# Another order for the small projections around the last two gate tiles

## The edit

The list of units has y2 and gl0 later and the gates of tiles 8 and 9 first, directly behind the gates of tile 7: this is the order in which weights are loaded and split. A second list, TURN, is the order in which TensorE takes them: gl1, gates 8, ga0, gates 9, then scores with y2, gl0 and ga1 between them. DONE translates a unit's place in the first list into its place in the second for every wait on `unit_done`. The raw buffers in u_raw and uc_hl join the ring from ga0 on. ScalarE and VectorE split gl0 while they work at tiles 8 and 9, and y2 leaves PSUM behind the first exponentials.

```diff
--- before.py
+++ after.py
@@ -70,9 +70,9 @@
 UNITS = [("u", 0), ("u", 1)] + OWN_UNITS[:4]
 for _s in range(2, KR):
     UNITS += [("u", _s)] + OWN_UNITS[2 * _s:2 * _s + 2] + [("gate", _s - 2)]
-UNITS += [("y2", 0), ("y2", 1), ("gl0", 0), ("gl0", 1), ("gate", KR - 2), ("gl0", 2), ("gl0", 3), ("gate", KR - 1)]
-for _name in ("gl1", "ga0", "ga1"):
-    UNITS += [(_name, i) for i in range(4)]
+UNITS += [("gate", KR - 2), ("gate", KR - 1)]
+for _name, _n in (("gl1", 4), ("ga0", 4), ("y2", 2), ("gl0", 4), ("ga1", 4)):
+    UNITS += [(_name, i) for i in range(_n)]
 UNITS += [("lru", k) for k in range(KR)]
 UNITS += [(name, i) for name in ("attn0", "attn1") for i in range(4)]
 UNITS += [("out", k) for k in range(KD)]
@@ -83,6 +83,13 @@
     if _b:
         UNITS += [("down", 2 * _b - 2), ("down", 2 * _b - 1)]
 U = {unit: n for n, unit in enumerate(UNITS)}
+
+
+
+TURN = [unit for unit in UNITS if unit not in (("gate", KR - 2), ("gate", KR - 1))]
+TURN.insert(TURN.index(("gl1", 3)) + 1, ("gate", KR - 2))
+TURN.insert(TURN.index(("ga0", 3)) + 1, ("gate", KR - 1))
+DONE = [TURN.index(unit) + 1 for unit in UNITS]
 N_UNITS = len(UNITS)
 
 
@@ -98,18 +105,18 @@
 LO_AT = {s: [U["u", s + 1] + i for i in (1, 2, 3, 4)] for s in range(2, KR - 1)}
 LO_AT[0] = [U["v", 1] + 1] + 3 * [U["u", 2] + 1]
 LO_AT[1] = [U["q0", 0] + 1] + 2 * [U["q0", 1] + 1] + [U["gate", 0] + 1]
-LO_AT[KR - 1] = [U["y2", 0] + 1, U["y2", 1] + 1, U["gl0", 0] + 1, U["gl0", 1] + 1]
+LO_AT[KR - 1] = [U["gate", KR - 2] + 1] + 3 * [U["gate", KR - 1] + 1]
 HI_AT = {s: LO_AT[s][1:] + [LO_AT[s + 1][0]] for s in range(KR - 1)}
-HI_AT[KR - 1] = LO_AT[KR - 1][1:] + [U["gate", KR - 2] + 1]
-
-BANK_OF = {"q0": 6, "q1": 7, "y0": 6, "y1": 7, "y2": 6, "gl0": 7, "gl1": 6, "ga0": 7, "ga1": 6}
-DVE_OUT = ["k", "gl0", "gl1", "ga0", "ga1"]
+HI_AT[KR - 1] = 4 * [U["gate", KR - 1] + 1]
+
+BANK_OF = {"q0": 6, "q1": 7, "y0": 6, "y1": 7, "gl1": 6, "ga0": 7, "y2": 6, "gl0": 7, "ga1": 6}
+DVE_OUT = ["k", "gl1", "ga0", "gl0", "ga1"]
 
 RAW, SPLIT = 3, 5
 B_RAW, B_SPLIT = 3, 1
 F_RAW, F_SPLIT = 11, 8
 F_RAW_ORDER = [0, 1, 4, 5, 6, 7, 8, 9, 10, 2, 3]
-N_B_RAW, N_B_SPLIT = U["gl0", 1], U["ga0", 2]
+N_B_RAW, N_B_SPLIT = U["ga0", 0], U["ga1", 0]
 XS, SQ = 5, 4
 OWN_T, KEY_T = W // OWN - 1, W // OWN
 
@@ -132,7 +139,7 @@
 LAST_OWN_SPLIT = max(n for n, (name, _) in enumerate(UNITS) if name in BANK_OF and n not in FULL)
 RING = [n - sum(m in ONCE for m in range(n)) for n in range(N_UNITS + 1)]
 RAW_SLOT = [RAW + B_RAW + F_RAW + ONCE[n] if n in ONCE else
-            ring(RING[n], RAW, RING[N_B_RAW], [None, RAW, None, None, RAW + 1, RAW + 2], RING[N_FFN], F_RAW)
+            ring(RING[n], RAW, RING[N_B_RAW], [RAW, None, RAW + 1, RAW + 2, None, None], RING[N_FFN], F_RAW)
             for n in range(N_UNITS)]
 SPLIT_SLOT = [None if n in FULL else ring(SPLITS[n], SPLIT, SPLITS[N_B_SPLIT], [SPLIT] + SPLIT * [None],
                                           SPLITS[N_FFN], F_SPLIT) for n in range(N_UNITS)]
@@ -330,10 +337,10 @@
 
         def done(*unit):
 
-            return U[unit] + 1
+            return DONE[U[unit]]
 
         def block_done(name):
-            return max(n for (what, _), n in U.items() if what == name) + 1
+            return max(DONE[n] for (what, _), n in U.items() if what == name)
 
         def banks(b, n=2):
 
@@ -354,16 +361,17 @@
                 name, i = UNITS[n]
                 last = before(n, RAW_SLOT)
                 if last in FULL:
-                    sync.wait_ge(unit_done, last + 1)
+                    sync.wait_ge(unit_done, DONE[last])
                 elif last is not None:
                     sync.wait_ge(w_lo_made, SPLITS[last + 1])
                 elif n >= N_FFN:
                     sync.wait_ge(unit_done, done("lru", KR - 1))
                     if n - N_FFN >= F_RAW - 2:
                         sync.wait_ge(w_lo_made, SPLITS[N_FFN])
-                        sync.wait_ge(unit_done, max(FULL) + 1)
+                        sync.wait_ge(unit_done, DONE[max(FULL)])
                 elif n in ONCE:
-                    sync.wait_ge(*((unit_done, LAST_OWN_SPLIT + 1) if ONCE[n] < ONCE_X else (h_kept, KR)))
+                    sync.wait_ge(*((unit_done, done("u", KR - 1)) if ONCE[n] < 2 else
+                                   (unit_done, DONE[LAST_OWN_SPLIT]) if ONCE[n] < ONCE_X else (h_kept, KR)))
                 elif RAW_SLOT[n] == RAW:
                     sync.wait_ge(taps, 3 * KR)
                 elif RAW_SLOT[n] > RAW:
@@ -690,39 +698,34 @@
                 gates(s - 2)
             pe.wait_ge(x_tok_made, KD)
             pe.wait_ge(act_out, 3)
+            for i in range(4):
+                own_unit("gl1", i)
+            turn_queries()
+            gates(KR - 2)
+            pe.wait_ge(act_out, 4)
+            for i in range(4):
+                own_unit("ga0", i)
+            gates(KR - 1)
+            scores(0)
+            pe.wait_ge(dve_out, 2)
             for i in range(2):
                 own_unit("y2", i)
-            turn_queries()
-            pe.wait_ge(act_out, 4)
+            scores(1)
+            pe.wait_ge(dve_out, 3)
             for i in range(2):
                 own_unit("gl0", i)
-            gates(KR - 2)
+            scores(2)
             for i in range(2, 4):
                 own_unit("gl0", i)
-            gates(KR - 1)
-
-            scores(0)
+            scores(3)
             pe.wait_ge(act_out, 5)
             for i in range(2):
-                own_unit("gl1", i)
-            scores(1)
-            for i in range(2, 4):
-                own_unit("gl1", i)
-            scores(2)
-            pe.wait_ge(dve_out, 2)
-            for i in range(2):
-                own_unit("ga0", i)
-            scores(3)
+                own_unit("ga1", i)
             turn_probs(0)
             for i in range(2, 4):
-                own_unit("ga0", i)
-            pe.wait_ge(dve_out, 3)
-            for i in range(2):
                 own_unit("ga1", i)
             turn_probs(1)
             turn_y(0, 8)
-            for i in range(2, 4):
-                own_unit("ga1", i)
             turn_probs(2)
             weigh_values(0)
             turn_y(8, 2)
@@ -778,7 +781,7 @@
                     act.wait_ge(w_loaded[RAW_SLOT[n]], 16 * raw_turn(n))
                     last = before(n, SPLIT_SLOT)
                     if last is not None:
-                        act.wait_ge(unit_done, last + 1)
+                        act.wait_ge(unit_done, DONE[last])
                     elif n >= N_FFN:
                         act.wait_ge(unit_done, done("attn1", 3))
                         act.wait_ge(merged, 5)
@@ -961,24 +964,26 @@
                     act.wait_ge(prep_dve, PREP_STEPS)
                 step(s)
 
-            hi_upto(U["gl0", 2] + 1)
             act.wait_ge(q_turned, 1)
             fn(q_hi[:], banks(0).rearrange("p (c q) -> p c q", c=4), ACT.Copy).then_inc(q_hi_made, 1)
-            own_out("y2", y_f[:, 1024:D_RNN])
-            hi_upto(U["gl0", 3] + 1)
             rate(KR - 2)
+            hi_upto(U["y2", 1] + 1)
             decay(KR - 2)
-            hi_upto(U["gate", KR - 1] + 1)
             input_gate(KR - 2)
             decay_half(KR - 2)
+            hi_upto(U["gl0", 0] + 1)
             gate_root(KR - 2)
             tanh_table()
 
             rate(KR - 1)
+            hi_upto(U["gl0", 1] + 1)
             decay(KR - 1)
             input_gate(KR - 1)
             decay_half(KR - 1)
+            hi_upto(U["gl0", 2] + 1)
             exps(0)
+            own_out("y2", y_f[:, 1024:D_RNN])
+            hi_upto(U["gl0", 3] + 1)
             gate_root(KR - 1)
             act.wait_ge(act_out, 5)
             fn(y_f[:], y_f[:], ACT.Gelu_apprx_tanh).then_inc(y_gelu, 1)
@@ -1271,25 +1276,26 @@
             for s in range(KR):
                 step(s)
 
-            lo_upto(U["gl0", 2] + 1)
+            gate_out(0)
             dve.wait_ge(q_hi_made, 1)
             tt(q_lo[:], banks(0).rearrange("p (c q) -> p c q", c=4), rd(q_hi[:]), ALU.subtract).then_inc(q_lo_made, 1)
-            lo_upto(U["gate", KR - 1] + 1)
+            lo_upto(U["y2", 0] + 1)
             gated_input(KR - 2)
+            lo_upto(U["gl0", 0] + 1)
             amplitude(KR - 2)
             recur(KR - 2)
-            lo_upto(U["gl1", 1] + 1)
-            gate_out(0)
+            gate_out(1)
+            lo_upto(U["gl0", 1] + 1)
             softmax_in(0)
             gated_input(KR - 1)
-            lo_upto(U["gl1", 3] + 1)
+            lo_upto(U["gl0", 2] + 1)
             softmax_in(1)
+            lo_upto(U["gl0", 3] + 1)
             softmax_out(0)
             softmax_in(2)
             amplitude(KR - 1)
             recur(KR - 1)
 
-            gate_out(1)
             softmax_in(3)
             gate_out(2)
             softmax_out(1)
```

## The computation

```python
h = rms_norm(x, norm_pre_mix)
lru_u, lru_y, q, k, v, g_lru_pre, g_attn_pre = split(h @ w_in, [1280, 1280, 1024, 256, 256, 1024, 1024])
g_lru, g_attn = sigmoid(g_lru_pre + b_gate[:1024]), sigmoid(g_attn_pre + b_gate[1024:])
# branch A: causal conv (width 4), two block-diagonal gates (16 blocks of 80), then the recurrence
u = conv(lru_u) + conv_b
r, i = sigmoid(u @ w_rg + b_rg), sigmoid(u @ w_ig + b_ig)
log_a = -8.0 * r * softplus(-lru_lambda)
h_t = exp(log_a) * h_(t-1) + sqrt(-expm1(2 * log_a)) * (i * u)
lru_out = h_t * gelu(lru_y)
# branch B: attention of 16 heads on 4 key heads, 128 keys, ALiBi, a sink per head
attn_out = sliding_window_sink_attention(q, k, v, attn_sinks)
merged = g_lru * (lru_out @ w_lru_br) + g_attn * (attn_out @ w_attn_br)
x = x + rms_norm(merged @ w_out, norm_post_mix)
h = rms_norm(x, norm_pre_ffn)
x = x + rms_norm((silu(h @ w_ffn_gate) * (h @ w_ffn_up)) @ w_ffn_down, norm_post_ffn)
```

## The kernel as it stood

| | us |
|---|---|
| median of 3 runs | 438.22 (437.85 to 438.73) |
| the profiled execution's own time | 436.37 |
| its span on the slowest core | 434.4 (all cores: 429.6 to 434.4) |
| busy TensorE / VectorE / ScalarE | 399.1 (92%) / 355.3 (82%) / 306.2 (70%) |
| granted clock of TensorE, by core | 0.958 to 0.975 |

### Its profile

One profiled execution on the slowest core, in us unless ns is written; L12 is line 12 of the kernel. 1 busy time (PEld: TensorE's weight loads), 2 busy tenths in 40 slices (PEclk: granted clock), 3 DMA queues, 4 the chain that ended last, 5 costly groups with the idle time before them and its releaser, 6 DMA issues.

```text
span 434.4 us, 4867 instructions; the slowest of 8 cores (429.6 to 434.4 us)
## 1 busy us (share of the span) xinstructions
PE 399.1 (92%) x1744; PEld 313.4 (72%) x1744; DVE 355.3 (82%) x397; ACT 306.2 (70%) x387; POOL 19.5 (4%) x43
## 2 busy tenths in 40 slices
PE   7899999999999999897594999999969999999994
PEld 6688987888888888686473655678757888887772
DVE  1797998789898988989845489998988989987883
ACT  3994448786868778696854785775778777677673
POOL 1000010020001100020200000000000000000000
PEclk9898999999999999999867999999986999999998
DMA  7854244753636245564995269959999999999961
GB/s 180 282 178 145 75 131 137 181 139 92 156 111 181 84 122 141 150 183 163 226 338 180 73 177 274 336 212 263 327 325 340 316 322 340 335 332 315 328 226 48
DMA packets 27464, 91.94 MB, mean 212 GB/s; under 512 B 3296, under 2 KB 5344, under 8 KB 26800
## 3 DMA queue, kind: packets, MB, share of 16 engines
q1 hardware_dynamic: 24976, 80.81, 59.5%
q0 software_dynamic: 2464, 10.82, 9.3%
HBM read 84.54 MB, written 0.52 MB: 196 GB/s over the span
## 4 chain that ended last, share of the span: by engine, by line
PE 33%; DVE 26%; DMA 17%; ACT 16%; issue 7%; SPq 0%; DVEq 0%; ACTq 0%
DMA f_raw<-w_units 12%; DVE uc L1121 8%; PE ps L461 6%; PE ps L495 6%; PE ps L497 5%; PE ps L496 5%; PE ps L507 5%; DVE g_i L1147 4%; PE ps L490 3%; DMA w_raw<-w_units 3%; ACT uc L814 3%; DVE u_raw L1114 2%; ACT L851 2%; DVE g_i L1136 2%; ACT g_r L846 2%
## 5 line engine op out<-in xcount | busy, mean ns | idle before, releaser
L1052 DVE TENSOR_TENSOR x_lo<-f_raw,x_hi 128x1024 fp32r<-128x1024 f32 x66 | 78.6, 1222 | 10.6 <-ACT x_hi L788 10.2
L788 ACT ACTIVATE x_hi<-f_raw 128x1024 fp32r<-128x1024 f32 x66 | 67.4, 1055 | 12.9 <-DMA f_raw<-w_units 12.9
L788 ACT ACTIVATE w_hi<-w_raw 128x1024 fp32r<-128x1024 f32 (+1 forms) x50 | 48.7, 982 | 27.6 <-DMA w_raw<-w_units 20.2
L1052 DVE TENSOR_TENSOR w_lo<-w_raw,w_hi 128x1024 fp32r<-128x1024 f32 (+1 forms) x50 | 56.6, 1134 | 12.7 <-ACT w_hi L788 12.7
L461 PE MATMUL ps<-x_hi,w_hi 128*128 128x512 f32 x160 | 50.9, 399 | 4.0 <-DVE x_lo L1062 4.0
L461 PE MATMUL ps<-x_lo,w_hi 128*128 128x512 f32 x160 | 50.8, 399 | 0.0
L461 PE MATMUL ps<-x_hi,w_lo 128*128 128x512 f32 x160 | 50.7, 399 | 0.0
L1121 DVE SCALAR_TENSOR_TENSOR uc<-u_raw,par,uc 128x1024 f32<-128x1024 f32 x30 | 38.6, 1285 | 2.8 <-ACT uc L814 2.1
L461 PEld LDWEIGHTS ps<-x_hi,w_hi 128*128 128x128 f32 x160 | 30.5, 192 | 11.1 <-issue 4.2
L495 PE MATMUL ps<-x_hi,h_hi 128*128 128x512 f32 x88 | 36.9, 420 | 0.9 <-DVE h_lo L1343 0.9
L490 PE MATMUL ps<-uc_hl,w_hi 128*128 128x512 f32 x80 | 25.0, 439 | 13.7 <-issue 6.9
(11 more groups left out here) (224 smaller groups left out, 821.2 us busy)
## 6 DMA issues: line engine op xcount, KB each, us to landing
f_raw<-w_units SPq DMA_DIRECT2D x67, 512.0 KB, 13.5
w_raw<-w_units SPq DMA_DIRECT2D x51, 512.0 KB, 5.2
b_raw<-w_units SPq DMA_DIRECT2D x15, 512.0 KB, 8.1
x_raw<-x_t SPq DMA_DIRECT2D x8, 512.0 KB, 9.2
mix_hl<-uc_hl POOLq DMA_DIRECT2D x8, 512.0 KB, 7.6
w_raw<-w_gates SPq DMA_DIRECT2D x8, 256.0 KB, 2.6
xl_f<-w_units SPq DMA_DIRECT2D x4, 512.0 KB, 10.1
mix_hl<-uc_hl POOLq DMA_DIRECT2D x12, 128.0 KB, 4.4
```

What stands on the lines that cost most here:

```text
L788: fn(shaped(hi_of(n)[:, c], n), raw_of(n), ACT.Copy).then_inc(w_hi_made, 1)
L1052: tt(shaped(lo_of(n)[:, c], n), raw_of(n), shaped(rd(hi_of(n)[:, c]), n), ALU.subtract).then_inc(w_lo_made, 1)
```

## A guess before measuring

Behind the last projection TensorE was taken to be bound by waits, then VectorE takes over. Tile 9 ending 5 us earlier leaves about 4 us at the LRU projection, passing through nearly whole: 434.2 us, range 431.0 to 438.0.

## Timing with the edit

The kernel now needs 1.2% more time.

The changed kernel takes 443.00 us (440.74 to 444.83, 4 runs) beside 438.04 us (437.69 to 438.73) for the kernel before in the same comparison. The ratio is 1.0115, 95% interval [1.0089, 1.0141]: 5 us slower. Two more comparisons, on two different chips, gave 1.0139 [1.0114, 1.0165] and 1.0149 [1.0124, 1.0175]. Times in this document are medians of all runs; the ratios leave out the few runs in which some cores ran at a lower granted clock.

The account below looks back on a forecast made before the run.

Parts of the forecast that it names:

- The waits of TensorE: Behind the last projection, TensorE idles 2.33, 5.49 and 6.01 us, together 13.8; two unsplit blocks move into the two long waits.
- the first wait: TensorE's 5.49 us before tile 8's gates: can't close, as tile 8's rows are DMA; tile 8 starts again near 217 us.
- Tile 9 done 5 us earlier: On TensorE, tile 9 was to end near 236 to 237 us rather than 241.7.
- the second wait: TensorE's 6.01 us before tile 9's gates, where tile 9's transfer follows tile 8's gates: said to be covered by ga0.
- 6 us less TensorE work behind it: Behind tile 9, TensorE has y2 and gl0 left instead of gl1 and ga0, 6 us less work.
- VectorE gives 1 us back: gl0 splits add 3.5 to 4.5 us to VectorE's busy stretch, against about 3 us of gaps; 5 us gain becomes about 4.
- The way to slower: gl0 waits for ga0's buffers ahead of tile 8's recurrence; late loads delay tile 9 and LRU loads: 440 us; slower 0.15.

## Review

### Why the prediction was wrong

The forecast was 434.2 us, range 431.0 to 438.0, with a chance of 0.15 for slower. Measured were 443.00 us beside 438.04.

**The main cause.** The changed order puts ScalarE's two splits of the y2 weights ahead of its decay of tile 8 (the exponential that tile 8's scan needs), and their weights land only at 231 and 235 us. So the decay starts at 235.8 instead of 224.6 us, though its input is ready at 224.5. Counted from an operation that both traces have, tile 8 is 12.2 us late. VectorE makes up 9.5 us of the delay, all its idle time before tile 9's scan, but the three gl0 splits of 1.2 us that moved into the same stretch then have no idle time left to fall into. With tile 8's operations put ahead of those splits of y2 and gl0, and nothing else altered, the kernel took 435.96 us where the changed kernel took 442.76 and the kernel before 435.87 on the same chip. In the kernel before, the decay held back by 10 us gave a ratio of 1.0018, three added VectorE passes of a split's size gave 1.0006, both together 1.0106, against 1.0139 for the whole change on the same chip as the last two. The changed kernel's delay is 12.2 us, though, 2.4 more than the 9.7 us by which VectorE's stretch between the scans of tiles 8 and 9 can shrink (24.8 us before, 15.1 with the hold). So alone, at its full length, the delay would have cost something too, by this estimate; that was not run. The prediction's sum held nothing for a delay of tile 8: it had the gates of tile 8 start where they did before, and took for granted that the tile's later steps would follow.

**The waits of TensorE.** The prediction had 13.8 us of waits, filled in good part by the gl1 and ga0 blocks. The 13.8 us were right, the filling was not: 11.9 us of waits were left. In the first wait gl1 takes the place of other work, y2 and half of gl0, and its own last weights landed late, so TensorE waited 9.2 us ahead of tile 8 instead of 7.8. Over the eight cores it was 8.0 to 10.4 us, 7.2 to 9.6 before. The prediction also had tile 8 start near 217 us, when its neighbour rows land. In the changed kernel it did wait for these rows, but they took up to 13.7 us to land instead of 10.4, and it started at 220.2. In the kernel before, the row names another end of that wait, VectorE's split of the gate weights at 217.8 us, about when the rows landed too. Two gl1 and two ga0 units of 512 KB are ordered just ahead of the rows in the changed kernel (from 203.8 to 205.1 us, the rows at 205.8); with the 1.5 MB bias table, ordered behind the rows, taken out of the way the rows came no sooner, so which transfer slows them is open.

**Tile 9 done 5 us earlier.** The prediction had TensorE end tile 9 near 236 to 237 us instead of 241.7. It ended at 241.1 us, 0.4 us later than before counted from the same operation. This step failed first, and it is where the forecast gain came from. I took the second wait as something that ga0 would hide. But it is a chain of its own: the gates of tile 8 end, then the transfer for tile 9 is ordered, then it lands. Tile 8's gates ended at 225.9 us instead of 226.3, 0.6 us later counted from the same operation, so tile 9's gates could not start before 235.65 (235.28 before, 1.4 us later by that count). The row of these gates does not name the transfer, but in the run with the decay held back ScalarE waited for it too, until 234.5 us, and TensorE began the gates at 234.7. Work laid beside a chain shortens the idle time and leaves the end of the chain where it is. 6 us less TensorE work behind it was right, and worth nothing, because TensorE doesn't set the end there: after the change it idles again behind VectorE, 1.4 and 1.7 us at a time.

**VectorE gives 1 us back.** The prediction took 1 us off the gain for the gl0 splits that moved to VectorE's busy stretch. The bookkeeping of the splits was right for the stretch, 3.4 us. It was offset against idle time that I had counted at 3 us and that was 9.5 with the wait ahead of the first scores. That idle time was slack of the order before and not a sign of a TensorE limit alone; with tile 8 first it is used up by six splits, 6.8 us, and a tile 8 that ends 2.4 us later than before, and that kernel ends level with the one before, where I forecast 4 us of gain. So even without the main cause the gain wasn't there.

**The way to slower.** It named gl0, which "sits ahead of tile 8's recurrence on VectorE and ScalarE", late loads in a crowded queue, and 440 us. That is the mechanism in kind, with the wrong unit: y2 stands in front of gl0 and ahead of the decay itself. The landing time of y2 could have been read off the order of the queue. y2 stands behind ga0 2 and 3, whose buffers come free only when tile 8's rows have landed, and those were known to land at about 217 us. Adding the 8 to 9 us that a unit needs in this stretch (8.2 and 9.1 us are the medians of the loads into b_raw and w_raw between 190 and 275 us in the kernel before) gives 225 to 226 us for the first and more for the second, already past the 224.6 us at which the decay ran. The chance of 0.15 was too small for that.

The Trainium skill, "PSUM — Partial Sum Buffer", section "Engine vs sequencer instructions", has the queues of ScalarE and VectorE as strict FIFO. By that rule a ready operation never passes a split that waits for weights. The trace agrees: ScalarE computed nothing between 224.45 and 230.96 us with tile 8's decay ready.

### What to carry to other kernels

When a change reorders loads, take every engine's program in turn and ask, for each wait on a transfer, what stands behind it: the landing time of the late unit, read from the queue's order and the buffers it waits for, is the start of all that follows. Filling an idle engine helps only if what it waited for gets earlier, or if the engine still sets the time where the filling work was taken from. Here the second wait was gates, order, transfer, a chain that the fill left as it was, and behind it VectorE set the time. Idle time on another engine is slack that a delay and added work share, and each looks free when tried alone.

### What was not expected of the hardware

- With TensorE at work from 210.5 us on but for 2.9 us, the granted clock from 216 to 227 us was 1.00 where it had been 0.69, and the gates of tile 8 took 5.7 us instead of 8.3. But from 206 to 218 us, around the new wait of 5.93 us, it was 0.72 where it had been 0.82. The slow start had moved to gl1. On five other cores, with waits of 4.0 to 7.8 us right ahead of tile 8, its first four passes still took 2.04 or 2.05 us. None of it reached the end, since tile 8 started 3.3 us later.
- Two transfers of 512 KB for tile 8's rows took 10.6 and 13.7 us to land in the changed kernel, 6.8 and 10.4 before, in a stretch (206 to 218 us) where the DMA share is near 1 in both, 0.91 and 0.97.
- One chip granted the cores a mean clock of 0.89 to 0.93 where the others granted 0.95 to 0.98; the kernel before took 446.05 us there and 435.83 to 438.22 elsewhere, and two kernels measured on both kinds of chip kept their ratios to it: the changed kernel with tile 8's operations first 1.0004 and 1.0006, the kernel before with the decay held 1.002 and 1.0018.
